# Branch A of a decoder block moved into the first attention slot, and parked in DRAM until its gates are there

**Profile.** One profiled execution on the slowest core, in us unless ns is written; L12 is line 12 of the kernel. 1 busy time (PEld: TensorE's weight loads), 2 busy tenths in 40 slices (PEclk: granted clock), 3 DMA queues, 4 the chain that ended last, 5 costly groups with the idle time before them and its releaser, 6 DMA issues.

```text
span 1621.5 us, 32665 instructions; the slowest of 8 cores (1611.0 to 1621.5 us)
## 1 busy us (share of the span) xinstructions
PE 1532.5 (95%) x11586; PEld 941.0 (58%) x11720; DVE 602.0 (37%) x1117; ACT 959.0 (59%) x1216; POOL 76.9 (5%) x134
## 2 busy tenths in 40 slices
PE   5899999989999999999999998979999999999999
PEld 1345555558888887777777776534444444444444
DVE  2455666530242432221322335545452251341321
ACT  3577777669999999998888886623141140230220
POOL 1000000000100000000100001001100000000000
PEclk9899999999999999999999999999999999999999
DMA  9556574235654305333562127465470201302002
GB/s 202 140 129 174 142 166 118 66 87 84 93 99 73 80 15 125 79 79 98 156 178 79 40 92 237 146 225 166 132 271 27 103 27 53 104 1 78 26 21 72
DMA packets 61786, 173.78 MB, mean 107 GB/s; under 512 B 22704, under 2 KB 23344, under 8 KB 59824
## 3 DMA queue, kind: packets, MB, share of 16 engines
q1 hardware_dynamic: 53648, 133.69, 26.9%
q0 software_dynamic: 7984, 37.98, 13.6%
HBM read 178.70 MB, written 48.89 MB: 140 GB/s over the span
## 4 chain that ended last, share of the span: by engine, by line
PE 88%; ACT 4%; issue 3%; DMA 2%; DVE 2%; another core or an unknown queue 0%; DVEq 0%; SPq 0%; ACTq 0%
PE psum L1560 14%; PE psum L1671 14%; PE psum L1664 14%; PE psum L1577 13%; PE psum L1513 7%; PE psum L1526 7%; PE psum L1620 6%; PE psum L1647 3%; ACT arena L1135 3%; PE psum L1633 3%; PE psum L1533 2%; PE psum L1607 2%; PE psum L1501 2%; DMA arena<-wch 1%; PE psum L1543 1%
## 5 line engine op out<-in xcount | busy, mean ns | idle before, releaser
L1135 ACT ACTIVATE arena<-psum,arena 128x1024 bf16<-128x1024 f32 (+3 forms) x640 | 599.2, 990 | 73.4 <-PE psum L1560 66.7
L1560 PE MATMUL psum<-arena 128*128 128x256 bf16 x2176 | 342.5, 273 | 24.2 <-ACT arena L1135 18.4
L1577 PE MATMUL psum<-arena 128*128 128x129 bf16 x4352 | 350.7, 220 | 8.5 <-DVE arena L1325 7.4
L1577 PEld LDWEIGHTS psum<-arena 128*128 128x128 bf16 x4352 | 296.3, 98 | 30.2 <-issue 12.5
L1560 PEld LDWEIGHTS psum<-arena 128*128 128x128 bf16 x2176 | 196.0, 97 | 119.3 <-issue 38.4
L1180 ACT ACTIVATE arena<-psum 128x512 f32<-128x512 f32 x128 | 75.9, 597 | 318.8 <-PE psum L1664 303.8
L1664 PE MATMUL psum<-arena 128*128 128x512 bf16 x1001 | 222.1, 379 | 1.2
L1671 PE MATMUL psum<-arena 128*128 128x512 bf16 x1004 | 220.6, 379 | 1.1
L1671 PEld LDWEIGHTS psum<-arena 128*128 128x128 bf16 x1024 | 100.2, 98 | 120.8
L1664 PEld LDWEIGHTS psum<-arena 128*128 128x128 bf16 x1024 | 99.7, 98 | 118.0
L1620 PE MATMUL psum<-arena 128*128 128x512 bf16 x512 | 133.8, 382 | 7.9 <-DMA arena<-wch 7.7
(11 more groups left out here) (93 smaller groups left out, 1079.9 us busy)
## 6 DMA issues: line engine op xcount, KB each, us to landing
arena<-xT SPq DMA_DIRECT2D x64, 512.0 KB, 4.7
arena<-wch SPq DMA_DIRECT2D x32, 768.0 KB, 5.7
w_b<-w POOLq DMA_DIRECT2D x32, 512.0 KB, 6.0
arena<-w_b SPq DMA_DIRECT2D x32, 512.0 KB, 10.2
arena<-x1s SPq DMA_DIRECT2D x32, 512.0 KB, 4.2
arena<-xown SPq DMA_DIRECT2D x32, 256.0 KB, 5.7
x1s<-arena POOLq DMA_DIRECT2D x32, 256.0 KB, 5.0
out<-arena SPq DMA_DIRECT2D x15, 512.0 KB, 2.9
```

The source lines that it names most:

```text
L1135: e.activation(out=PT[t % NPT][:, c0:1024], in_=psum[:, 1024 * sp + c0:1024 * (sp + 1)], func=AF.Exp, scale=SCALE, bias=biasv[:, bc:bc + 1 ...
L1560: ins = e.matmul(bank(2 * sp + i // 2)[:, 256 * (i % 2):256 * (i % 2) + 256], lhsT=KTg[g][:, h, r * 128:(r + 1) * 128], rhs=Qz[idx % 2][:, ...
L1577: ins = e.matmul(bank(4 + a // 3)[:, 129 * (a % 3):129 * (a % 3) + 129], lhsT=PT[t % NPT][:, a * 128:(a + 1) * 128], rhs=Vg[g][:, r, h * V ...
```

**Timings so far.**

| | before |
|---|---|
| median of 3 (us) | 1621.35 (1620.55 to 1621.54) |
| profiled execution (us) | 1623.01 |
| its span on the slowest core (us) | 1621.5 |
| other cores, spans (us) | 1611.0 to 1617.5 |
| TensorE busy | 1532.5 us, 95% |
| ScalarE busy | 959.0 us, 59% |
| VectorE busy | 602.0 us, 37% |
| chain that ended last, share of TensorE | 88% |

**Reference program.**

```python
h = rmsnorm(x, norm1_g)
u, q, k, v, gl = split(h @ w_in)                 # 512 | 512 | 512 | 512 | 2 x 1024
ya = causal_multiscale_pool(u) @ w_branch_a      # branch A: 512 -> 1024
yb = differential_attention(q, k, v) @ w_branch_b  # branch B: 512 -> 1024, 4 heads, two softmaxes each
g = sigmoid(gl + gate_b).reshape(B, S, 2, D)
merged = g[:, :, 0] * ya + g[:, :, 1] * yb
x = x + merged @ w_out
h2 = rmsnorm(x, norm2_g)
x = x + square(relu(h2 @ w_ff1)) @ w_ff2
```

**Patch.** All four slots' `u` and `pm` jobs now run in attention slot 3, and so does branch A for all of them: a new job `ba` (four 512-column matmuls, 32 jobs in all) multiplies `mixed` with `w_branch_a`. Its result is copied from PSUM to one of two f32 staging tiles, and GpSimd stores that to a DRAM buffer `yas` (256 KB for a job). In the later slots only branch B is left of `br`; branch A's tile is read back from DRAM into one of two buffers, and gated from there. The side budget in slot 3 goes from one matmul a tile to two, the phase starts at tile 14 in place of 54, the ring tiles that hold gate and branch weights lose branch A's 256 columns of each 1024 (3,072 to 2,560 columns), `mixed` no longer goes to DRAM and back, and the activations of slot 0 for its gates are loaded after the third attention slot, not after the last. The last two quarters of the last block of `w_ff1` are loaded after the gates of slot 0.

```diff
         for s in (3, 2, 1, 0):
             ring_seq += [("fo", n, s) for n in range(8)]
-            ring_seq += [("wo", 0, s), ("wo", 1, s)] if s > 1 else [("wu", 0, s)] if s > 0 else []
+            ring_seq += [("wo", 0, s), ("wo", 1, s)] if s > 1 else []
...
+            if j.kind == "ba":
+                add("ya_st", j)
+                if j["fo"] % 2 == 1:
+                    wa_next(j)
+            if j.kind == "br":
+                ya_next()
                 k, _ = self.ring_at[("fo", j["fo"], j["s"])]
...
             fq.extend([Job("halo", 8, "dve", g=g) for g in range(4)])
             first = {}
-            for s, nxt in ((2, 1), (1, 3), (3, None)):
+            ba = []
+            for s, nxt in ((2, 1), (1, 0), (0, 3), (3, None)):
...
-                fq.extend([u[0], u[1], pm[0], u[2], pm[1], u[3], pm[2], pm[3]])
-        at(54, phase3)
+                fq.extend([u[0]] + ba[:4] + [u[1]] + ba[4:] + [pm[0], u[2], pm[1], u[3], pm[2], pm[3]])
+                ba = [Job("ba", 4, "dve", s=s, fo=fo) for fo in range(8)]
...
+            fq.extend(ba)
+        at(14, phase3)
...
                 if fo > 0:
-                    out += [Job("br", 4, "dve", s=s, fo=fo - 1, br=br) for br in range(2)]
+                    out.append(Job("br", 4, "dve", s=s, fo=fo - 1, br=1))
...
+        at(ENDS[11] + 2, lambda: add("hT", 0, None))
...
-        bud = {3: 1, 2: 2, 1: 3, 0: 4}
+        bud = {3: 2, 2: 2, 1: 3, 0: 4}
...
-        add("hT", 0, None)
...
+                elif k == "ya":
+                    n = st[1]
+                    s, fo = ya_order[n]
+                    if n < 2:
+                        e.wait_ge(ya_out[0], 256)
+                        e.wait_ge(ya_out[1], 256)
+                        e.wait_ge(job_mm, ba_jobs[-1].num + 1)
+                    else:
+                        e.wait_ge(ya_d, n - 1)
+                    r = 128 * (8 * s + fo)
+                    e.dma_start(out=yab[n % 2], in_=yas[r:r + 128, :]).then_inc(ya_in[n % 2], 16)
...
-                        e.dma_start(out=ring[r][:, 0:3072], in_=wch[n * 128:(n + 1) * 128, :]).then_inc(ring_in[r], 16)
...
+                        e.dma_start(out=ring[r][:, 0:2560], in_=wch[n * 128:(n + 1) * 128, :]).then_inc(ring_in[r], 16)
...
+                elif k == "ya_st":
+                    j = st[1]
+                    wait_ev(e, j)
+                    r = 128 * (8 * j["s"] + j["fo"])
+                    e.dma_start(out=yas[r:r + 128, :], in_=yst[j["fo"] % 2]).then_inc(ya_out[j["fo"] % 2], 16)
...
+                    elif j.kind == "ba":
+                        n = ba_jobs.index(j)
+                        if n >= 2:
+                            e.wait_ge(ya_out[n % 2], 16 * (n // 2))
...
+                        e.tensor_copy(out=yst[n % 2], in_=b).then_inc(ev_d, 1)
                     elif j.kind == "br":
...
+                        s, fo = j["s"], j["fo"]
+                        n = ya_order.index((s, fo))
+                        ga, gb = gts[(fo % 2) * 2], gts[(fo % 2) * 2 + 1]
+                        wait_ev(e, gate_jobs[(s, fo, 1)])
+                        e.scalar_tensor_tensor(out=gb, in0=gb, scalar=1.0, in1=b, op0=ALU.add, op1=ALU.mult).then_inc(ev_d, 1)
+                        e.wait_ge(ya_in[n % 2], 16 * (n // 2 + 1))
+                        e.scalar_tensor_tensor(out=ga, in0=ga, scalar=1.0, in1=yab[n % 2], op0=ALU.add, op1=ALU.mult).then_inc(ya_d, 1)
...
+                        e.tensor_tensor(out=merged[:, fo, :], in0=ga, in1=gb, op=ALU.add).then_inc(merge_ok, 1)
...
+                    elif j.kind == "ba":
+                        s, fo = j["s"], j["fo"]
+                        n = ba_jobs.index(j)
...
+                        ins = e.matmul(b, lhsT=waR[(n // 2) % 2][:, fo % 2, kk * 128:(kk + 1) * 128], rhs=mixed[:, kk, :], start=(kk == 0), stop=last)
```

More of the change, by code:

```diff
@@ L395, in lead @@
                 flush_dq()
-            if k == 0 and j.kind == "out" and j["s"] > 1 and j["hf"] == 0 and j["blk"] == 0:
-                add("mix_in", j["s"] - 1, j)
         gap = {"gate": 1400}
@@ L475, in build, with wa_next, ya_next, J_u @@
             at(i, lambda i=i, n=n: add("precast", n, i))
-        at(3, lambda: add("small_ld"))
-        at(34, lambda: add("hT", 2, None))
-        at(44, lambda: add("wu3"))
+        at(2, lambda: add("small_ld"))
+        at(3, lambda: add("hT", 2, None))
+        at(4, lambda: add("wu3"))
+        wa_n, ya_n = [0], [0]
+        def wa_next(user):
+            if wa_n[0] < 16:
+                add("wa", wa_n[0], user)
+                wa_n[0] += 1
+        def ya_next():
+            if ya_n[0] < 32:
+                add("ya", ya_n[0])
+                ya_n[0] += 1
+        for _ in range(2):
+            at(5, lambda: wa_next(None))
         at(120, lambda: add("half_gb"))
-        def J_u(s, g, ring, post=None):
-            j = Job("u", 8, "dve", s=s, g=g, ring=ring)
+        def J_u(s, g, post=None):
+            j = Job("u", 8, "dve", s=s, g=g)
             j.post = post
             return j
[L486 to L489, removed]
+        def J_pm(s, g):
+            return Job("pm", 1, "dve", s=s, g=g)
         def phase3():
@@ L493, in phase3, with ya_first @@
             first = {}
-            for s, nxt in ((2, 1), (1, 3), (3, None)):
+            ba = []
+            for s, nxt in ((2, 1), (1, 0), (0, 3), (3, None)):
                 def more(j, nxt=nxt):
-                    if nxt:
+                    if nxt is not None:
                         add("hT", nxt, j)
[L498 to L502, removed]
+                        first[nxt].nb = tile_no[0] + 14
+                u = [J_u(s, g, more if g == 3 else None) for g in range(4)]
                 first[s] = u[0]
-                pm = [J_pm(s, g, spill if g == 3 and s < 3 else None) for g in range(4)]
-                fq.extend([u[0], u[1], pm[0], u[2], pm[1], u[3], pm[2], pm[3]])
-        at(54, phase3)
+                pm = [J_pm(s, g) for g in range(4)]
+                fq.extend([u[0]] + ba[:4] + [u[1]] + ba[4:] + [pm[0], u[2], pm[1], u[3], pm[2], pm[3]])
+                ba = [Job("ba", 4, "dve", s=s, fo=fo) for fo in range(8)]
+            def ya_first(j):
+                ya_next()
+                ya_next()
+                for n in range(4):
+                    load_xr(n)
+            ba[-1].post = ya_first
+            fq.extend(ba)
+        at(14, phase3)
         def start_ring():
@@ L510, in start_ring @@
                 ring_next(k)
-            for n in range(4):
-                load_xr(n)
         at(ENDS[3], start_ring)
@@ L524, in F3 @@
                 if fo > 0:
-                    out += [Job("br", 4, "dve", s=s, fo=fo - 1, br=br) for br in range(2)]
+                    out.append(Job("br", 4, "dve", s=s, fo=fo - 1, br=1))
             return out
         def F4(s):
[L529 to L539, removed]
+            return [Job("out", 8, "dve", s=s, hf=hf, blk=b) for hf in range(2) for b in range(4)]
         def all_work():
-            last_pm = None
             for s, eidx in ((3, 3), (2, 7), (1, 11), (0, 15)):
-                f3 = F3(s, (lambda j, s=s: add("hT", s - 1, j)) if s > 1 else None)
-                if last_pm:
-                    f3 = f3[:4] + [last_pm] + f3[4:]
+                after = (lambda j, s=s: add("hT", s - 1, j)) if s > 1 else None
+                if s == 0:
+                    after = lambda j: (add("w1", 3, 2), add("w1", 3, 3))
+                f3 = F3(s, after)
                 for j in f3:
-                    if j.kind == "br" and j["br"] == 1:
+                    if j.kind == "br":
                         j.nb = ENDS[eidx] + 18
@@ L557, in build @@
             base = ENDS[7] if q < 2 else ENDS[11]
-            for jj in range(4):
+            for jj in range(2 if q == 3 else 4):
                 at(base + 3 + ((q % 2) * 4 + jj) * 5, lambda q=q, jj=jj: add("w1", q, jj))
+        at(ENDS[11] + 2, lambda: add("hT", 0, None))
         at(STARTS[15] + 2, lambda: add("g2t"))
@@ L711, in build_nc @@
     wub = dbf("wub", [128, 4096])
-    wch = dbf("wch", [1024, 3072])
+    wch = dbf("wch", [1024, 2560])
+    wab = dbf("wab", [1024, 512])
+    yas = nc.dram_tensor("yas", [32 * 128, 512], F32, kind="Internal").ap()
     wob = dbf("wob", [256, 4096])
@@ L738, in build_nc @@
         ost_in = [sem(f"ost_in{i}") for i in range(2)]
-        wo_in, g2t_in, g2_in, mix_in = (sem(n) for n in ("wo_in", "g2t_in", "g2_in", "mix_in"))
+        wo_in, g2t_in, g2_in = (sem(n) for n in ("wo_in", "g2t_in", "g2_in"))
+        hT0_in = sem("hT0_in")
+        wa_in, ya_in = ([sem(f"{n}{i}") for i in range(2)] for n in ("wa_in", "ya_in"))
+        ya_out = [sem(f"ya_out{i}") for i in range(2)]
         w1_in = [sem(f"w1_in{i}") for i in range(4)]
@@ L759, in build_nc @@
         job_mm, ev_a, ev_d = sem("job_mm"), sem("ev_a"), sem("ev_d")
+        ya_d = sem("ya_d")
         pool_d, merge_ok, gb_ok = sem("pool_d"), sem("merge_ok"), sem("gb_ok")
@@ L812, in build_nc @@
```

(103 more changed lines are left out.)

18 lines of the change are left out of this document (4 added, 14 removed).

**Forecast.** ScalarE was taken to bound slot 3, TensorE the later slots and drain. 37 us gained less 18 us (13 slot 3, 3 slot 2, 2 drain) gave 19 us, 1602 us, 8 times in 10 between 1588 and 1618.

**Effect.** Change in run time: +1.0%.

The changed kernel took 1637.74 us (median; 1636.39 to 1640.93) against 1621.32 us before: a ratio of 1.0102, 95% interval 1.0088 to 1.0115. It is slower by 1%, where 1602 us was predicted.

A forecast was written before the change was run, and what follows sets the result against it.

The forecast's parts named there:

- slot 3 had 37 us of room: Attention slot 3: 276 us bound by ScalarE, less some 239 us of TensorE work, leaves about 37 us for moved matmuls.
- late stores and the filled slot would cost 13 us of slot 3: Slot 3: staging tiles wait for stores landing late behind a 512 KB cast, and filling is imperfect; 13 us lost.
- the prediction's way to a slower time: Slot 3: nearly every staging tile waits, 3 us for each of 16 pairs; ends near 1632 us; slower had chance 0.12.
- 37 us leave the path in the later slots and the drain: Later slots and drain, bound by TensorE: 164 matmuls at 0.226 us each move to slot 3, 37 us off the path.
- the drain would lose 2 us to DMA: Drain: branch A's read-back adds 256 KB per ring tile, which shrinks by 128 KB; 2 us lost to waits.

**Why the prediction was wrong.**

The main cause: the room that the prediction counted on in attention slot 3 was not there in a form that the work could use. A full tile there (1,024 columns) took 1.005 us when empty and 1.106 us with one wide (512-column) matmul, so that TensorE already set the pace wherever a side matmul stood; the change puts two into a tile, which then takes 1.322 us. Moving 113 wide matmuls (24.4 us) into slot 3 lengthened it by 21.0 us, from 255.0 to 276.0; and the drain, out of which 124 of them (26.8 us) came, became only 9.3 us shorter; 7.7 of the 17.5 us that are missing there went to weight loads that were now queued behind read-backs of branch A. The other slots came to +2.8 us, in sum +14.5 us.

- **That slot 3 had 37 us of room: wrong, and the step that failed.** It was read as a stretch of 276 us, bound by ScalarE, less 239 us of TensorE work. The work was about right: a full tile needs 892 ns of TensorE (four score matmuls 109 ns apart, eight against V 57 ns), and with the narrower tiles and some 27 us of side jobs slot 3 comes to about 234 us, an estimate. But the stretch ran 21 us into the next slot; slot 3 took 255.8 us on that core. The 17 to 21 us that are left lie in pieces of 0.11 us, what an empty full tile leaves TensorE (1.005 less 0.892 us), and a wide matmul is twice as long. The scores have two buffers, so TensorE gets at most one tile ahead and cannot save the pieces up. The first wide matmul in a tile therefore cost 0.10 us, and the second its whole 0.216 us. Doubling 96 wide matmuls in the kernel before, 20.7 us of TensorE work and nothing else, lengthened slot 3 by 23.9 us in the median, and by 20 to 22 us on the four cores on which TensorE did not also stand still for 2.8 to 4.7 us for a reason that the trace does not show.

  That ScalarE was 97% busy there was true, but that share does not say which engine sets the pace: its records overlap. ScalarE's timeline of the kernel before:

```profile
369.97 7.14 ACT L1135 ACTIVATE arena<-psum,arena 128x1024 bf16<-128x1024 f32 x7 [0.31 <-PE psum L1560]
```

  An exponential of 1,024 columns is recorded with 1,124 ns in the mean, and seven of them in a row take 7.14 us: six starts of 1.00 us and one record.

  The Trainium skill, "ScalarE: Activation LUTs", section "What ACT_TABLE_LOAD costs", gives about 280 ns + 0.833 ns a column for an activation whose bias is a pointer, and an overlap of about 93 ns between neighbours. The first is 1,133 ns here, an estimate, beside 1,124 ns in the trace; the overlap came out larger, at some 120 ns.

- **That late stores and the filled slot would cost 13 us of slot 3: right that there is such a wait, wrong in its size and number.** A store did land late behind a 512 KB cast, as the prediction had it, and VectorE and then TensorE waited, but only once: slot 3 took 274.0 to 274.6 us on the three cores where TensorE did not wait for it, and 279.2 and 279.3 us on the two where it waited 2.5 and 2.8 us. The other stores, on which the prediction's way to a slower time rested, cost nothing that shows: with 30 of 32 left out, and that one wait still there, slot 3 took 275.7 us against 276.0. Stores landed after 3.6 us, not 5.0. The prediction's slower way also adds up to 1650 us (1602 and 16 times 3), not to the 1632 that it names, so that the measured time, close to 1632, does not speak for it. What the filled slot did cost was the pairs: two side matmuls a tile in place of one cost 5.0 us in the kernel before, with no other change, and with branch A's matmuls in the changed kernel cut to a quarter of their columns, 15 us of TensorE time less in slot 3, the slot was 9.3 us shorter.

- **That 37 us leave the path in the later slots and the drain: mis-sized.** Nothing left slots 2, 1 and 0 on balance: the queue filled them with the next jobs (244, 206 and 114 wide matmuls, against 257, 188 and 108), and they kept their length within 4 us. All that came out came out of the drain, 26.8 us. The price of a wide matmul was 0.216 us and not 0.226: sixteen in 3.62 us include the last one's end. The Trainium skill, "TensorE: Matmul & The Clock Gate", section "Back-to-back issue gap", gives N / 2.4 + 2.5 ns for a single matmul by itself, by which 512 columns take 215.8 ns, an estimate, and about 131 ns for one in a stream of weight loads and matmuls. Here they start 216 ns apart in such a stream, as the first figure has it and not the second.

- **That the drain would lose 2 us to DMA: mis-sized, 17.5 us were lost.** With the weight loads queued ahead of the read-backs the drain fell by 7.7 us, and the kernel to 1.0037 of before. With the read-backs left out it fell by another 3.8 us. The last 6.0 us were not isolated. In the trace of that last run TensorE waits 6.9 us for merged tiles where it waited 2.0 in the kernel before: the u jobs that stood between the last branch job of slot 1 and its output projection are gone, and the gating of both branches now follows the branch job. The granted clock of that run's drain is 0.95 on its slowest core, against 0.99 before (0.93 in the changed kernel). How the 6 us divide between these two stays open.

- **In sum** no run of the changed kernel was better than neutral: with all the losses of the drain by the read-backs gone the time was 1625.60 us in one run, against 1623.82 us before. TensorE's work is conserved, and it was moved out of stages that TensorE bound into tiles that TensorE bound as soon as they held it. One way was left untried: the changed kernel with one side matmul a tile. By the lengths of the tiles a pair and an empty tile take 0.115 us more than two tiles with one matmul each; for the 81 pairs in full tiles that is 9 us, an estimate that no run shows.

**What to carry to other kernels.**

Moving work into a stage pays only if the engine that does the work is idle there, and in pieces that the work fits into. Measure that idle time from the starts of its instructions (matmuls 57, 109 and 216 ns apart here) within the stage's true boundaries, and by the tile, not from how busy another engine is; or put the same amount of dummy work there first, which here showed 20 to 24 us for 20.7 us at once. When a buffer moves to DRAM, look at what its read-back is queued in front of: a load that waits for a consumer holds up the loads behind it, and moving one line gave back 7.7 us.

**What the runs showed of the hardware.**

- Records of neighbouring exponentials overlap: 1,124 ns long in the mean, 1.00 us apart. ScalarE's busy time in slot 3 (247.67 of 255.79 us) thus overstates what it needs.
- After a wait of 4.10 us TensorE ran at its lower clock: eight wide matmuls took 3.57 us where eight took 1.89 us elsewhere in that drain. The clock is one of two levels, 1.2 and 2.4 GHz, and the granted clock of the drain, 0.93, is their mean over time; by it some 16 of the 114.5 us ran at the lower level, an estimate, against some 3 of 126.7 us before. The Trainium skill, "TensorE: Matmul & The Clock Gate", section "Wait — 56ns, not 53.3ns?", has matmuls of 512 columns start 426.7 ns apart at the lower and 215.7 ns at the higher; seven steps of 426.7 ns and the last one's end give about 3.6 us, an estimate, as in the trace.
